# Half-unit loads and splits between the input tiles at the start, and one more weight slot for the second FFN

### What does this kernel compute?

```python
def layer(x):                       # x: 1 x 1024 x 1024 float32; d_ff = 2752
    x = x + 0.5 * rmsnorm(swiglu(rmsnorm(x, g_ffn1_pre), w1_gate, w1_up, w1_down), g_ffn1_post)
    z = rmsnorm(x, g_mix_pre) @ w_in          # pool channels | q | k | v
    mix = concat(pool_mixer(z), dilated_window_attention(z)) @ w_out   # 3 head groups
    x = x + rmsnorm(mix, g_mix_post)
    return x + 0.5 * rmsnorm(swiglu(rmsnorm(x, g_ffn2_pre), w2_gate, w2_up, w2_down), g_ffn2_post)
```

### What was edited?

The loads of units 0 and 1 are cut into column halves and stand between the input tiles; ScalarE's and VectorE's splits follow the same order, and TensorE takes the steps of the two units in the order (0,0) (0,1) (1,0) (1,1) and then k by k for both. Warm-up goes from 28 to 26 products. The norm's small matmuls move one k later inside units 2 and 3. The memory of the near group's probabilities (`probs0`) becomes weight slot 15, which joins the ring at unit U_GU2 + 5 once the probabilities have been transposed; slot 10 joins two units later than before.

```diff
-WARM_UP = 28
+WARM_UP = 26
+LAST_SLOT = RING3 + PLAIN
-             ... U_OUT + 7: [(9, 0), (9, 1)], U_GU2 + 5: [(10, 0), (10, 1)]}
+             ... U_OUT + 7: [(9, 0), (9, 1)], U_GU2 + 5: [(LAST_SLOT, 0), (LAST_SLOT, 1)],
+             U_GU2 + 7: [(10, 0), (10, 1)]}
         probs0 = over(at + 8 * D, "probs0", [P, HPG, KEYS0])
+        raws.append(over(at + 8 * D, f"raw{LAST_SLOT}", [P, 2, D]))
+        slots.append(over(at + 8 * D, f"slot{LAST_SLOT}", [P, 2, D], F32R))
...
                     elif slot == 10:
                         task_ready(sp, "pv0")
+                    elif slot == LAST_SLOT:
+                        task_ready(sp, f"p0_{KT0 - 1}")
...
-                for n in (0, 1):
-                    cols = slice(n * CH, (n + 1) * CH)
-                    sp.dma_start(raw(0)[:, cols], io["weights"][0, :, cols]).then_inc((first_in, raw_in[RAW_CELL[0]])[n], 16)
-                for k in range(DT):
+                def load_half(u, n):
+                    cols = slice(n * CH, (n + 1) * CH)
+                    sp.dma_start(raw(u)[:, cols], io["weights"][u, :, cols]).then_inc((half_in[u], raw_in[RAW_CELL[u]])[n], 16)
+                def load_x(k):
                     sp.dma_start(x_raw[:, k, :], io["xT"][:, k, :]).then_inc(x_in[k], 16)
-                    if k == 1:
-                        load(1)
+                load_half(0, 0)
+                load_x(0)
+                load_x(1)
+                load_half(1, 0)
+                load_x(2)
+                load_x(3)
+                load_half(0, 1)
+                load_x(4)
+                load_half(1, 1)
+                for k in range(5, DT):
+                    load_x(k)
                 load(2)
...
+                    half_hi_of(0, 0)
                     act.wait_ge(gain_in, 16)
                     x_hi(0)
-                    act.wait_ge(raw_in[RAW_CELL[0]], 16)
-                    act.activation(unit(0, 0)[:, CH:D], raw(0)[:, CH:D], ACT.Copy).then_inc(hi_done, 1)
                     x_hi(1)
+                    half_hi_of(1, 0)
+                    x_hi(2)
+                    x_hi(3)
                     x_square(0)
-                    hi(1)
-                    for k in range(2, DT):
-                        x_hi(k)
-                        if k in (3, 5):
-                            x_square(k // 2)
+                    half_hi_of(0, 1)
+                    x_hi(4)
+                    x_square(1)
+                    half_hi_of(1, 1)
+                    x_hi(5)
+                    x_square(2)
+                    x_hi(6)
+                    x_hi(7)
                     x_square(3)
                     hi(2)
...
                 def first_units():
-                    for k in range(DT + 2):
-                        if k < DT:
-                            if k == 0:
-                                pe.wait_ge(first_lo, 1)
-                            if k == KH:
-                                lo_ready(pe, 0)
-                            pe.wait_ge(xlo_done, k + 1)
-                            unit_step(0, k)
-                        if k == 2:
-                            lo_ready(pe, 1)
-                        if k >= 2:
-                            unit_step(1, k - 2)
+                    for u, k in [(0, 0), (0, 1), (1, 0), (1, 1)] + [(u, k) for k in range(2, DT) for u in (0, 1)]:
+                        if k == 0:
+                            pe.wait_ge(half_lo, u + 1)
+                        if k == KH:
+                            lo_ready(pe, u)
+                        pe.wait_ge(xlo_done, k + 1)
+                        unit_step(u, k)
...
-                        if u == 2 and k == 4:
+                        if u == 2 and k == 5:
                             first_norm_sums()
-                        if u == 3 and k == 1:
+                        if u == 3 and k == 2:
                             first_norm_spread()
```

More of the change, by code:

```diff
@@ L91 @@
 AT_END = 4
-WARM_UP = 28
+WARM_UP = 26
 WARM_X2 = 12
 PLAIN = 3
+LAST_SLOT = RING3 + PLAIN
 JOIN_RAW = {n: [(RING3 + n, 1)] for n in range(PLAIN)}
 JOIN_RAW |= {GU1: [(n, 1) for n in range(RING1)], U_MID + RING1: [(n, 1) for n in range(RING1, RING2)],
-             U_OUT + 5: [(11, 0), (11, 1)], U_OUT + 7: [(9, 0), (9, 1)], U_GU2 + 5: [(10, 0), (10, 1)]}
+             U_OUT + 5: [(11, 0), (11, 1)], U_OUT + 7: [(9, 0), (9, 1)], U_GU2 + 5: [(LAST_SLOT, 0), (LAST_SLOT, 1)],
+             U_GU2 + 7: [(10, 0), (10, 1)]}
 JOIN_HI = {n: [(RING3 + n, 0)] for n in range(PLAIN)}
@@ L323, in layer_program @@
         probs0 = over(at + 8 * D, "probs0", [P, HPG, KEYS0])
+        raws.append(over(at + 8 * D, f"raw{LAST_SLOT}", [P, 2, D]))
+        slots.append(over(at + 8 * D, f"slot{LAST_SLOT}", [P, 2, D], F32R))
+        assert 8 * D <= 4 * HPG * KEYS0
         sb("region_h1", [P, 2, FT, TH])
@@ L328, in layer_program @@
         piece_in = [{w: sem(f"piece_in{n}_{w}") for w in PIECES} for n in (0, 1)]
+        half_in = [sem(f"half_in{n}") for n in (0, 1)]
         x_in = [sem(f"x_in{n}") for n in range(DT)]
-        (const_in, gain_in, first_in, first_hi, first_lo, table_in, x_again, dist_in, late_in, band_in, row_in, row2_in, out_done, memsets, hi_done,
+        (const_in, gain_in, half_hi, half_lo, table_in, x_again, dist_in, late_in, band_in, row_in, row2_in, out_done, memsets, hi_done,
          lo_dve, used, xhi_done, xlo_done, sq0_done, sq0_added, nat0_done, ms0_done, r0_done, diag0_done,
@@ L337, in layer_program @@
             sem(n) for n in (
-                "const_in gain_in first_in first_hi first_lo table_in x_again dist_in late_in band_in row_in row2_in out_done memsets hi_done lo_dve "
+                "const_in gain_in half_hi half_lo table_in x_again dist_in late_in band_in row_in row2_in out_done memsets hi_done lo_dve "
                 "used xhi_done xlo_done sq0_done sq0_added nat0_done ms0_done r0_done diag0_done bc0_done rbc0_done "
@@ L569, in x_hi, with half_hi_of @@
                             .then_inc(xhi_done, 1)
+                    def half_hi_of(u, n):
+                        act.wait_ge((half_in[u], raw_in[RAW_CELL[u]])[n], 16)
+                        cols = slice(n * CH, (n + 1) * CH)
+                        act.activation(unit(u, 0)[:, cols], raw(u)[:, cols], ACT.Copy).then_inc((half_hi, hi_done)[n], 1)
+                    half_hi_of(0, 0)
                     act.wait_ge(gain_in, 16)
                     x_hi(0)
-                    act.wait_ge(raw_in[RAW_CELL[0]], 16)
-                    act.activation(unit(0, 0)[:, CH:D], raw(0)[:, CH:D], ACT.Copy).then_inc(hi_done, 1)
                     x_hi(1)
+                    half_hi_of(1, 0)
+                    x_hi(2)
+                    x_hi(3)
                     x_square(0)
-                    hi(1)
-                    for k in range(2, DT):
-                        x_hi(k)
-                        if k in (3, 5):
-                            x_square(k // 2)
+                    half_hi_of(0, 1)
[6 more added lines that the diff above has]
+                    x_hi(7)
                     x_square(3)
@@ L631, in gate_up @@
                     act.activation(tok_sq[:, 0:1], neg_half[:, 0:1], ACT.Copy).then_inc(table_in, 1)
-                    act.wait_ge(first_in, 16)
-                    act.activation(unit(0, 0)[:, 0:CH], raw(0)[:, 0:CH], ACT.Copy).then_inc(first_hi, 1)
                     split_x()
@@ L1081, in gate_up, with half_lo_of, x_lo @@
                 def gate_up():
[L1083 to L1086, removed]
+                    def half_lo_of(u, n):
+                        dve.wait_ge(*((half_hi, u + 1), (hi_done, u + 1))[n])
+                        cols = slice(n * CH, (n + 1) * CH)
+                        dve.tensor_tensor(unit(u, 1)[:, cols], raw(u)[:, cols], unit(u, 0)[:, cols].bitcast(F32), ALU.subtract)\
+                            .then_inc((half_lo, lo_dve)[n], 1)
+                    def x_lo(k):
                         dve.wait_ge(xhi_done, k + 1)
@@ L1091, in gate_up @@
                                                  op0=ALU.mult, op1=ALU.subtract).then_inc(xlo_done, 1)
-                        if k == 0:
[L1093 to L1097, removed]
+                    half_lo_of(0, 0)
+                    x_lo(0)
+                    x_lo(1)
+                    half_lo_of(1, 0)
+                    x_lo(2)
+                    x_lo(3)
+                    half_lo_of(0, 1)
+                    x_lo(4)
+                    half_lo_of(1, 1)
+                    for k in range(5, DT):
+                        x_lo(k)
                     dve.wait_ge(sq0_done, 4)
```

### What does the profiler show before the change?

The page is one execution under the profiler, slowest core; times in us unless marked ns, Lnnn a source line. Parts: engine busy times, 40 slices in busy tenths (PEclk is TensorE's granted clock), DMA queues, the critical chain, the costliest instruction groups (busy, mean ns, idle before and its releaser), DMA issues.

```text
span 694.3 us, 12502 instructions; the slowest of 8 cores (689.7 to 694.3 us)
## 1 busy us (share of the span) xinstructions
PE 678.7 (98%) x4096; PEld 643.4 (93%) x4096; DVE 501.2 (72%) x709; ACT 344.9 (50%) x525; POOL 102.0 (15%) x94
## 2 busy tenths in 40 slices
PE   6999999999999999999999999999999999999996
PEld 6999999999999999999999999999888888888874
DVE  3679998878887887888624235764977545898884
ACT  5955344243244234364633333543654635887772
POOL 1013231131131122100100111422002000000000
PEclk9899999999999999999999999999999999999999
DMA  8412222222222222134565444445863076999991
GB/s 219 162 32 95 78 76 78 92 77 76 90 79 77 76 80 80 39 122 140 174 203 190 137 139 128 146 152 173 298 223 133 19 255 189 335 339 316 336 353 57
DMA packets 35806, 105.28 MB, mean 152 GB/s; under 512 B 4304, under 2 KB 4368, under 8 KB 35616
## 3 DMA queue, kind: packets, MB, share of 16 engines
q1 hardware_dynamic: 34560, 101.07, 44.4%
q10 hardware_dynamic: 592, 2.19, 1.1%
q0 software_dynamic: 592, 1.23, 0.9%
HBM read 103.60 MB, written 0.52 MB: 150 GB/s over the span
## 4 chain that ended last, share of the span: by engine, by line
PE 91%; DMA 4%; DVE 2%; issue 1%; ACT 1%; SPq 0%; POOL 0%; DVEq 0%; POOLq 0%; ACTq 0%
PE ps L1611 28%; PE ps L1613 27%; PE ps L1612 27%; DMA raw<-weights_dram 3%; PE ps L1804 3%; DMA plain_raw<-weights_dram 1%; PE ps L1810 1%; DVE slot L957 1%; PE ps L1904 1%; PE ps L1916 1%; PE ps L1682 1%; PE ps L1892 0%; PE ps L1679 0%; PE ps L2016 0%; PE ps L1765 0%
## 5 line engine op out<-in xcount | busy, mean ns | idle before, releaser
L957 DVE TENSOR_TENSOR slot<-raw,slot 128x1024 fp32r<-128x1024 f32 x138 | 163.8, 1224 | 82.8 <-ACT slot L559 82.4
L1611 PE MATMUL ps<-x_ops,op 128*128 128x344 f32 x564 | 180.7, 320 | 0.0
L1612 PE MATMUL ps<-x_ops,op 128*128 128x344 f32 x564 | 180.5, 320 | 0.0
L1613 PE MATMUL ps<-x_ops,op 128*128 128x344 f32 x564 | 180.4, 320 | 0.0
L559 ACT ACTIVATE slot<-raw 128x1024 fp32r<-128x1024 f32 x138 | 142.3, 1059 | 45.6 <-DMA raw<-weights_dram 40.1
L1611 PE MATMUL ps<-h,slot 128*128 128x344 f32 x336 | 107.7, 321 | 0.8 <-DVE h L1078 0.6
L1613 PE MATMUL ps<-h,slot 128*128 128x344 f32 x336 | 107.5, 320 | 0.0
L1612 PE MATMUL ps<-h,slot 128*128 128x344 f32 x336 | 107.3, 319 | 0.0
L1611 PEld LDWEIGHTS ps<-x_ops,op 128*128 128x128 f32 x564 | 106.0, 188 | 0.2 <-issue 0.2
L1613 PEld LDWEIGHTS ps<-x_ops,op 128*128 128x128 f32 x564 | 105.9, 188 | 0.0
L1612 PEld LDWEIGHTS ps<-x_ops,op 128*128 128x128 f32 x564 | 105.8, 188 | 0.0
(11 more groups left out here) (221 smaller groups left out, 975.1 us busy)
## 6 DMA issues: line engine op xcount, KB each, us to landing
raw<-weights_dram SPq DMA_DIRECT2D x138, 512.0 KB, 8.1
op_raw<-weights_dram SPq DMA_DIRECT2D x80, 256.0 KB, 2.8
x_raw<-xT_dram SPq DMA_DIRECT2D x8, 344.0 KB, 11.6
x1T<-xT_dram SPq DMA_DIRECT2D x8, 344.0 KB, 4.5
band<-band_dram ACTq DMA_DIRECT2D x1, 1280.0 KB, 5.4
plain_raw<-weights_dram SPq DMA_DIRECT2D x2, 512.0 KB, 11.6
plain_raw<-weights_dram SPq DMA_DIRECT2D x2, 256.0 KB, 3.9
g_mix_post<-g_mix_post_dram ACTq DMA_DIRECT2D x1, 512.0 KB, 7.5
```

The costliest lines, as they stand in the source:

```text
L957: dve.tensor_tensor(unit(u, 1), raw(u), unit(u, 0).bitcast(F32), ALU.subtract).then_inc(lo_dve, 1)
L1611: pe.matmul(acc, s[0], m[0], start=first, stop=False)
L1612: pe.matmul(acc, s[0], m[1], start=False, stop=False)
L1613: return pe.matmul(acc, s[1], m[0], start=False, stop=last)
```

### How long did it take before?

| | |
|---|---|
| median of 3 runs | 696.61 us (694.58 to 697.44) |
| the profiled execution's own time | 695.99 us |
| its span on the slowest core | 694.3 us (cores: 689.7 to 694.3) |
| TensorE (PE) busy | 678.7 us (98%) |
| VectorE (DVE) busy | 501.2 us (72%) |
| ScalarE (ACT) busy | 344.9 us (50%) |
| DMA | 105.28 MB, mean 152 GB/s |

### Did it help?

The kernel now needs 0.9% less time.

The kernel after takes 689.6 us, the kernel before 695.6 us (medians of four executions each); the ratio of the comparison is 0.991, with a 95% interval of 0.989 to 0.993, so 4.8 to 7.9 us less.

What follows compares the result with a forecast made beforehand. TensorE, busy 678.7 of 694.3 us, was taken as the bound, so only its idle or slowly clocked stretches could be won. 696.6 less 4.3 (start) less 1.3 (second FFN) gave 691.0 us, range 688.0 to 694.5.

Steps and rivals of the forecast that it cites:

- The start, up to the end of units 0 and 1: TensorE's first two units: 3.01 us idle and slow clock go, end near 26 instead of 32.3, 6 us earlier.
- The gaps: TensorE in units 0 and 1: small gaps of about 1.5 us in all remain, with no slow clock.
- The rate of the tiles: Input loads at the start: tiles assumed to land at the rate they do in the kernel before.
- The 6 us of this step: TensorE, units 0 and 1: their end comes 6 us earlier, near 26 instead of 32.3.
- What is given back: Norm step to pair 2: of 6 us, 4.3 us last; TensorE waits some 1.5 us for pair 2's first operand.
- the 4.3: The start's counted gain: 4.3 us of the 6 us lasts past pair 2's first operand.
- the one I gave: ScalarE's scaled tiles ahead of pair 1's pieces hardly move, so the norm step comes forward to about 33.7, 3.9 us.
- The second FFN: Weight stream limits; one more slot moves 512 KB in earlier slack, 1.5 us at 344 GB/s, nearly the whole 1.59 us wait.
- I count 1.3 us: Second FFN: gain counted for one more weight slot, against TensorE's 1.59 us idle in 647 to 668.
- The way to a slower end: Units 0 and 1: idle gaps keep the clock low, 84 matmuls lose 11 us, about 700 us; slower given 0.06.

### Why was the prediction right, and which of its terms were off?

**The cause.** The kernel became 6.0 us faster (prediction 5.6) because TensorE's first two units run with almost no wait and at full clock, and because one more weight slot takes away the wait late in the second FFN. With the new start but without the slot the mean span of a core fell by 3.6 us (give or take 1.2), with the slot alone by 2.6 us (give or take 0.8). In the profiled runs of the two kernels the start accounts for 4.2 us of the mean and the second FFN for 1.7 us.

**The start, up to the end of units 0 and 1: right in kind, a size off, and the match of the mean was luck.** I predicted that the wait of 3.0 us ahead of the third tile and the low clock behind it would go, with gaps of 1.5 us left and an end near 26. On the slowest core after there was no gap and the end came near 24.5; on the others the waits for input in these units were 0 to 0.6 us. The gaps are the term that was mis-sized. The rate of the tiles, from which they were estimated, held: ScalarE took the first and the third tile, both straight from the load, at these times, before (core 6) and after (core 2):

```profile
8.73 0.87 ACT L568 ACTIVATE x_ops<-x_raw,g_pre 128x688 fp32r<-128x688 f32 x1 [3.55 <-DMA x_raw<-xT_dram]
...
14.41 0.87 ACT L568 ACTIVATE x_ops<-x_raw,g_pre 128x688 fp32r<-128x688 f32 x1 [0.34 <-DMA x_raw<-xT_dram]
```

```profile
6.39 0.87 ACT L588 ACTIVATE x_ops<-x_raw,g_pre 128x688 fp32r<-128x688 f32 x1 [1.31 <-DMA x_raw<-xT_dram]
...
10.75 0.87 ACT L588 ACTIVATE x_ops<-x_raw,g_pre 128x688 fp32r<-128x688 f32 x1 [1.01 <-DMA x_raw<-xT_dram]
```

Between the two, 1200 KB are loaded in 5.7 us before and 944 KB in 4.4 us after: 211 and 217 KB in a microsecond. At that rate the third tile's low part is there near 12.7, and the 24 matmuls ahead of its step keep TensorE at work from 9.23 to 13.0.

The 6 us of this step were read from core 6, where the two units ended at 32.3. The mean of the cores ended them at 30.8 before and at 24.9 after, so the mean gain of 5.9 us met the 6 because both ends were put too late, by 1.5 and by 1.1 us.

The Trainium skill's page "TensorE: Matmul & The Clock Gate", Part 1, says that a gate sets the array's clock by how busy the engine has been lately, to 1.2 GHz when it idled and 2.4 GHz when it was busy. The trace agrees: the same matmul came every 0.29 us after the wait and every 0.16 us later, and eight dummy products put into the idle time of the kernel before, with nothing else changed, brought seven of eight cores to a granted clock of 1.00 and the norm sums 1.2 us earlier.

**Three parts of the start share the gain.** TensorE's order alone moved the projections (the stage behind the first FFN, which tells how much of the gain lasted) 1.7 us earlier, the splits in halves and in the new order 1.1 us more, the halves loaded between the tiles 1.3 us more, of which up to 0.5 us, by my estimate, is the shorter warm-up. The halves matter since with a whole split TensorE stood 1.2 to 3.3 us waiting for VectorE to finish unit 1.

The Trainium skill's page "Perfetto Trace Analysis", section "Optimizing Scalar/DVE Operations", advises breaking up ScalarE's and VectorE's instructions where these engines are not saturated but make others wait. The 1.1 us agree with it.

**What is given back: right in sum, wrong in place.** I predicted that 6 us at the end of the units would shrink to 4.3, by a wait of 1.5 us for pair 2's first operand (6 less 1.5 is 4.5; the last 0.2 us have no term). The mean gain of the cores went from 5.9 us at the end of the units (the norm sums' start less the steps of unit 2 ahead of them) to 4.2 where the projections begin. From core 6 before to the slowest core after, the projections moved by 5.8 us (477.6 to 471.8), so the 4.3 holds for the mean and not for the core it was read from. But the wait at pair 2 is only 0.5 us; another of up to 1.2 us (mean 0.7) stands earlier, where TensorE needs the diagonal matrices (`diag`) with which it spreads the norm's factors. The reason is the one I gave: ScalarE's chain of scaled tiles hardly moved, so the norm step came to 33.2, 4.4 us earlier, and not by the full gain. Moving ScalarE's work on pair 1's pieces ahead of those tiles removed the wait for the diagonals and brought pair 2 forward by 0.5 us (0.9 us counted from the norm sums), with the wait at pair 2 unchanged. What remains is VectorE's nearly solid work from the norm step to that operand, 18.5 us in the kernel after and 18.9 with the pieces moved.

**The second FFN: the mechanism right, the size wrong.** "I count 1.3 us" is the term that was mis-sized. It was read from one core's idle time of 1.59 us. From the projections to the end the mean of the cores gained 1.7 us, with the slot alone too (its whole span 2.6 us, give or take 0.8). The slack that the slot uses was there on every core: the DMA share 96 to 104 us behind the start of a core's projections was 0.27 to 0.56 before and 0.63 to 0.93 after. Two things were left out. The wait differs by core, 0 to 2.8 us in the same execution before, and the kernel's time is that of the slowest. And the wait can lower the clock: here is core 0 of the kernel before, TensorE's timeline:

```profile
663.88 0.77 PE L1611 MATMUL ps<-slot,h2T 128*128 128x512 f32 x1 [2.04 <-DVE slot L957]
664.44 0.63 PE L1612 MATMUL ps<-slot,h2T 128*128 128x512 f32 x1
664.87 0.63 PE L1613 MATMUL ps<-slot,h2T 128*128 128x512 f32 x1
...
667.36 0.39 PE L1613 MATMUL ps<-slot,h2T 128*128 128x512 f32 x1
667.59 0.39 PE L1611 MATMUL ps<-slot,h2T 128*128 128x512 f32 x1
```

Eight matmuls from 663.88 to 667.36 take 3.5 us where eight at the later spacing of 0.23 take 1.9. So this core lost 2.0 + 1.6 us, and it took 218.9 us from the projections to its end; with the slot every core of the kernel after took 214.9 to 215.1.

The Trainium skill's page "HBM Reference", section "Specifications (TRN2)", gives about 358 GB/s for each core when both cores of a pair stream. The trace lies a little under it: 344 GB/s with the DMA engines fully busy before, 338 after. The rate did not change; the slot only let 512 KB move earlier, when the DMA share was 0.67.

**The way to a slower end** (idle gaps that hold the clock low for both units, 700 us) did not occur: the granted clock from 9 to 36 us was 1.00 on all eight cores after.

### What carries over to other kernels?

Where one engine's whole-tile operation stands ahead of the input that the busiest engine needs next, cut it in halves and put loads, splits and products in one order of need; here each of the three moved the projections by 1.1 to 1.7 us and the change kept all. Price a wait on the busiest engine over all cores and with the slow matmuls behind it, not by the idle time of one core. Follow a gain at the start through the next chain that didn't move: of 5.9 us, 4.2 lasted, and 1.2 us of the rest went into two waits (mean 0.7 and 0.5) for what ScalarE and VectorE still did in their old order.

### What did the runs show that I had not expected?

The cores came closer: spans of 689.7 to 694.3 us before, 684.9 to 686.8 after. Before, the clock from 9 to 36 us ranged from 0.87 to 1.00 between cores, and the wait of one core in the second FFN was 0 and of another 2.8 us; with both gone, the slowest core gained more than the mean (7.5 and 5.9 us).

The start is now held by the warm-up: on all eight cores after, TensorE's first step follows the last warm-up product at once, 0.4 to 3.0 us after VectorE had the first tile ready. Whether a shorter warm-up would gain more was not tested.

A wait and the low clock don't go hand in hand by length. At the start a longest wait of 1.7 us was followed by a clock of 0.94 on one core of the kernel before, while with TensorE's new order alone a core with a wait of 2.6 us stayed at 1.00.
